# A decoder layer on eight cores: the last tile's FF1 partly unnormalised, its last scalings in wide pieces, and norm sums of middle tiles from three bfloat16 terms

### What is the reference?

```python
D_MODEL = 1024; BATCH = 4; SEQ = 8192; D_FF = 4 * D_MODEL; EPS = 1e-6

def rmsnorm(x, g):
    xf = x.astype(jnp.float32)
    xf = xf * lax.rsqrt(jnp.mean(xf * xf, axis=-1, keepdims=True) + EPS)
    return xf.astype(x.dtype) * g

def reference(x, mem, g_mix, w_in, ..., w_out, g_ffn, w_ff1, w_ff2, g_final):
    h = rmsnorm(x, g_mix[i])
    proj = h @ w_in[i]                       # q, k, v, u, qm
    ...
    y = jnp.concatenate([y_attn, y_pool, y_mem], axis=-1)
    x = x + y @ w_out[i]
    h2 = rmsnorm(x, g_ffn[i])
    a = jax.nn.relu(h2 @ w_ff1[i])
    x = x + (a * a) @ w_ff2[i]
    return rmsnorm(x, g_final)
```

### What does the change do?

Three things are edited.

- In the middle tiles (the second to the seventh of a core's own), the sum of squares of the norm before FF1, and that of the norm before the input projections of the tile after the next where there is one, are split into three bfloat16 terms by two ScalarE copies and two VectorE subtractions. The sum over partitions is then three bfloat16 matmuls instead of one float32 one. Twelve sums are touched: six before FF1 and six before input projections (the latter issued in the first to the sixth own tile). The stat before FF1 moves from position 11 to 13. The K evictions of the third own tile and the later ones move from VectorE to ScalarE.
- In the last tile, the first eight FF1 groups read activations with the gain alone and are multiplied by the reciprocal root later; the other 24 read normalised ones. `late` goes.
- At the end, the square of the last chunk of the last part goes to a second float32 matmul instead of being added on VectorE, and the part is scaled in three wide VectorE operations, each with one store, instead of eight operations on VectorE and GpSimd with eight stores.

```diff
+        ones_b = sb("ones_b", [128, 128], BF16)
...
+            def splits(self, two):
+
+                (ta, bta), (tb, btb) = [(t_[:, 0:TOK].bitcast(BF16), b_) for t_, b_ in two]
+                t = [(ta[:, 0:TOK], bta), (ta[:, TOK:2 * TOK], bta), (tb[:, 0:TOK], btb)]
+
+                def high(i):
+                    T.op("act", lambda: nc.scalar.copy(out=t[i][0], in_=self.acc), reads=self.b_acc, writes=[t[i][1]])
+
+                def rest(i):
+                    out, b_ = (self.acc, self.b_acc) if i == 0 else (t[2][0], [btb])
+                    T.op("dve", lambda: nc.vector.tensor_tensor(out=out, in0=self.acc, in1=t[i][0], op=ALU.subtract),
+                         reads=[t[i][1]] + self.b_acc, writes=b_)
+                    if i == 1:
+                        self.terms = t
+                return [lambda: high(0), lambda: rest(0), lambda: high(1), lambda: rest(1)]
+
             def stat(self):
                 m_, bm_ = next_mm()
-                mm_ops(m_[:, 0:self.n], bm_, [(ones[:], self.acc, [b_ones] + self.b_acc)])
+                if self.terms is None:
+                    mm_ops(m_[:, 0:self.n], bm_, [(ones[:], self.acc, [b_ones] + self.b_acc)])
+                else:
+                    mm_ops(m_[:, 0:self.n], bm_, [(ones_b[:], t_, [b_ones, b_]) for t_, b_ in self.terms])
...
-                    evac("dve" if j > NHALO else "act", KT[:, ol, slot * TOK:(slot + 1) * TOK], m_, [bm_], [b_KT[slot]])
+                    evac("dve" if j == NHALO + 1 else "act", KT[:, ol, slot * TOK:(slot + 1) * TOK], m_, [bm_], [b_KT[slot]])
...
-                R += [(Pbuf[i][:].rearrange("p h t -> p (h t)").bitcast(F32), [b_P[i]]) for i in range(NPB)]
-                R += [(val[:], b_val), (den[:], b_den)]
...
-                        if late is not None:
-                            T.op("dve", lambda: nc.vector.tensor_tensor(out=r_, in0=r_, in1=late.acc, op=ALU.mult),
-                                 reads=late.b_acc, writes=br_)
                         T.op("dve", lambda: nc.vector.tensor_tensor(out=aT[:, a_, :], in0=r_, in1=r_, op=ALU.mult),
                              reads=br_, writes=[b_aT[a_]])
 
-                    if late is None:
-                        held.append(finish)
-                    elif f_ < 4:
-                        st.setdefault("finish", []).append(finish)
-                    else:
-                        for g in st.pop("finish", []):
-                            g()
-                        finish()
+                    held.append(finish)
...
             def ff2_part(part, d, lo, hi):
 
                 def f():
+                    release()
...
-            if last:
-                side = [(d + 1.2, lambda d=d: ln2.gain(d)) for d in range(8)]
-                side += [(d + 1.5, lambda d=d: ln2.square(d)) for d in range(8)]
-            elif first:
+            if first or last:
                 raw2 = LN(X[j % 2], b_X[j % 2], G_FFN, hT, b_hT, ACC[0])
-                side = [(len(tail[0:1]) + d + 1.2, lambda d=d: raw2.gain(d)) for d in range(8)]
-                side += [(len(tail[0:1]) + d + 1.5, lambda d=d: ln2.square(d)) for d in range(8)]
+                o = len(tail[0:1]) if first else 0
+                side = [(o + d + 1.2, lambda d=d: raw2.gain(d)) for d in range(8)]
+                side += [(o + d + 2.3, lambda d=d: ln2.square(d)) for d in range(8)]
             else:
                 side = [(d + 2, lambda d=d: ln2.square(d)) for d in range(8)]
-                side += [(11, ln2.stat)] + [(12 + 0.5 * k, lambda k=k: ln2.norm(k)) for k in range(8)]
+                if first:
+                    side += [(11, ln2.stat)] + [(12 + 0.5 * k, lambda k=k: ln2.norm(k)) for k in range(8)]
+                else:
+                    side += list(zip((9.3, 9.8, 10.3, 10.8), ln2.splits(SQ)))
+                    side += [(13, ln2.stat)] + [(13.6 + 0.6 * k, lambda k=k: ln2.norm(k)) for k in range(8)]
...
+                    side += list(zip((24, 25, 26, 28), a2.splits(SQ)))
                 side += [(44, lambda j=j: load_x("pool", (j + 1) % 2, xr[j + 1 - NHALO]))]
+            if first or last:
+                side += [(1.5, ln2.stat)] + [(2.4 + 0.6 * k, lambda k=k: ln2.norm(k)) for k in range(8)]
...
-                    side += [(48 + 8 * i + d + 1, lambda d=d, fl=fl: fl.square(d)) for d in range(8)]
+                    side += [(48 + 8 * i + d + 1, lambda d=d, fl=fl: fl.square(d))
+                             for d in range(8 if i + 1 < len(PARTS) else 7)]
...
+                    if i + 1 == len(PARTS):
+                        end = {}
+
+                        def square7(fl=fl):
+                            i_ = cnt["sq"] % len(fl.sq)
+                            cnt["sq"] += 1
+                            end["s"] = (fl.sq[i_][0][:, 0:fl.n], fl.sq[i_][1])
+                            T.op("act", lambda: nc.scalar.activation(out=end["s"][0], in_=fl.x3[:, 7, :], func=AF.Square),
+                                 reads=[fl.b_x[7]], writes=[end["s"][1]])
+
+                        def stat7(fl=fl):
+                            m_, bm_ = next_mm()
+                            mm_ops(m_[:, 0:fl.n], bm_, [(ones[:], fl.acc, [b_ones] + fl.b_acc),
+                                                        (ones[:], end["s"][0], [b_ones, end["s"][1]])])
+                            fl.rstd(m_, bm_)
+
+                        def finish(k0, k1, q, sem, fl=fl, i=i, lo=lo, hi=hi):
+                            x4 = fl.x3[:, k0:k1, :]
+                            T.op("dve", lambda: nc.vector.tensor_tensor(
+                                out=x4, in0=x4, in1=fl.acc.unsqueeze(1).to_broadcast([128, k1 - k0, fl.n]), op=ALU.mult),
+                                reads=fl.b_acc, writes=fl.b_x[k0:k1])
+                            T.dma(q, sem, outd[n_own - 1][:, k0:k1, lo:hi], xl[:, k0:k1, lo:hi], reads=fl.b_x[k0:k1])
+
+                        side.append((48 + 8 * i + 8, square7))
+                        tail_out = [stat7] + [lambda a_=a_: finish(*a_) for a_ in (
+                            (0, 3, "sp", last_sem[0]), (3, 6, "act", last_sem[1]), (6, 8, "sp", last_sem[2]))]
+                        continue
...
-                run(stage_K(j, ln2, PARTS), side)
+                run(stage_K(j, PARTS, raw=(ln2, hT, b_hT, 8)), side)
```

More of the change, by code:

```diff
@@ L246, in build_nc @@
         T.op("dve", lambda: nc.vector.memset(ones[:], 1.0 / D), writes=[b_ones])
+        T.op("dve", lambda: nc.vector.memset(ones_b[:], 1.0 / D), writes=[b_ones])
         T.op("act", lambda: nc.scalar.activation(out=sq[0][:, 0:1], in_=ones[:, 0:1], func=AF.Square),
@@ L420, in __init__ @@
                 self.sq = SQ_HALO if early == "halo" else SQ_EARLY if early else SQ
-                self.first = None
+                self.first = self.terms = None
             def square(self, k):
@@ L909, in build_nc, with stage_K @@
         b_last = [bufs(f"last{i}_", 8) for i in range(len(PARTS))]
-        def stage_K(j, late=None, parts=None, raw=None):
+        def stage_K(j, parts=None, raw=None):
             xi, bxi = X[j % 2], b_X[j % 2]
@@ L1294, in build_nc @@
                 side += att_side(j + 1, 1.76, 4) if first else att_side(j + 1, 1.875)
-                if first:
-                    side += [(1.5, ln2.stat)] + [(2.4 + 0.6 * k, lambda k=k: ln2.norm(k)) for k in range(8)]
                 pst = pool_steps(j + 1)
@@ L1301, in build_nc @@
                     side += ln_side(a2, 10 if first else 6.2, 2, 33.5, 35.2, 1.2)
+                    side += list(zip((24, 25, 26, 28), a2.splits(SQ)))
                 side += [(44, lambda j=j: load_x("pool", (j + 1) % 2, xr[j + 1 - NHALO]))]
+            if first or last:
+                side += [(1.5, ln2.stat)] + [(2.4 + 0.6 * k, lambda k=k: ln2.norm(k)) for k in range(8)]
             if last:
-                side += [(1.5, ln2.stat)]
                 xl = X[j % 2]
@@ L1327, in build_nc @@
                     outs += [lambda n_=n_, k=k, put=put: put(n_, k) for n_, k in enumerate(order)]
[L1328 to L1333, removed]
+                    at = 48 + 8 * i + 10
+                    side += [(at, outs[0])] + [(at + 0.5 + 0.7 * n_, f) for n_, f in enumerate(outs[1:9])]
+                    side += [(at + 2.5 + 0.7 * n_, f) for n_, f in enumerate(outs[9:])]
                 if f_ is not None:
```

### What did one profiled run look like?

One profiled execution on the slowest core, in us unless ns is written; L12 is line 12 of the kernel. 1 busy time (PEld: TensorE's weight loads), 2 busy tenths in 40 slices (PEclk: granted clock), 3 DMA queues, 4 the chain that ended last, 5 costly groups with the idle time before them and its releaser, 6 DMA issues.

```text
span 1559.6 us, 28054 instructions; the slowest of 8 cores (1547.4 to 1559.6 us)
## 1 busy us (share of the span) xinstructions
PE 1504.7 (96%) x9578; PEld 759.5 (49%) x9743; DVE 939.6 (60%) x1427; ACT 748.3 (48%) x1146; POOL 143.2 (9%) x198
## 2 busy tenths in 40 slices
PE   7989989999999999999999999999999999999997
PEld 3445535544554445554455445554455444554446
DVE  4686566664665647655566647556466555556665
ACT  6658664534544354542645335443536335444125
POOL 2011110101101110001000010001000000100001
PEclk9999999999999999999999999999999999999999
DMA  9798698758869568777557583346635383433642
GB/s 287 202 281 219 137 184 153 148 152 282 164 166 208 171 232 188 180 194 234 185 162 202 171 290 117 145 146 214 230 109 184 114 257 110 174 128 133 212 172 74
DMA packets 47418, 285.04 MB, mean 183 GB/s; under 512 B 6192, under 2 KB 11440, under 8 KB 15920
## 3 DMA queue, kind: packets, MB, share of 16 engines
q1 hardware_dynamic: 30480, 179.34, 33.8%
q0 software_dynamic: 15504, 103.62, 29.1%
q10 hardware_dynamic: 1296, 0.29, 0.1%
HBM read 283.55 MB, written 46.92 MB: 212 GB/s over the span
## 4 chain that ended last, share of the span: by engine, by line
PE 86%; DMA 6%; issue 3%; DVE 2%; ACT 2%; ACTq 0%; DVEq 0%; POOL 0%; SPq 0%; POOLq 0%
PE mm L406 73%; PE ob L804 7%; PE sc L779 4%; DMA ring<-wall 3%; DMA wscratch<-ring 1%; DMA colr<-acc 1%; PE sc L672 1%; DMA X<-xh 1%; DVE acc L437 0%; ACT P L427 0%; PE sc L406 0%; PE mm L1135 0%; ACT Vd L568 0%; ACT sq L427 0%; DVE X L1013 0%
## 5 line engine op out<-in xcount | busy, mean ns | idle before, releaser
L406 PE MATMUL mm<-aT,ring 128*128 128x512 bf16 (+2 forms) x2150 | 453.4, 361 | 16.9 <-DMA ring<-wall 6.7
L406 PE MATMUL mm<-h2T,ring 128*128 128x512 bf16 x1980 | 458.5, 379 | 9.6 <-issue 8.3
L781 ACT ACTIVATE P<-sc 128x1024 bf16<-128x1024 f32 x256 | 247.7, 1021 | 190.8 <-PE sc L779 189.8
L406 PEld LDWEIGHTS mm<-aT,ring 128*128 128x128 bf16 x2208 | 201.6, 98 | 213.8 <-issue 16.2
L406 PEld LDWEIGHTS mm<-h2T,ring 128*128 128x128 bf16 x2048 | 191.2, 98 | 222.9 <-issue 12.8
L786 DVE TENSOR_TENSOR P<-P,E 128x1024 bf16<-128x1024 bf16 x224 | 156.1, 701 | 190.7 <-ACT P L781 190.7
L950 ACT ACTIVATE rt<-mm 128x512 f32<-128x512 f32 x226 | 134.8, 596 | 212.6 <-PE mm L406 168.4
L963 DVE TENSOR_TENSOR aT<-rt 128x512 bf16<-128x512 f32 x224 | 161.7, 736 | 72.4 <-ACT rt L950 70.4
L427 ACT ACTIVATE sq<-X 128x512 f32<-128x512 f32 (+2 forms) x196 | 118.3, 610 | 137.3 <-DVE X L992 86.9
L406 PE MATMUL mm<-hT,ring 128*128 128x512 bf16 x659 | 146.3, 379 | 0.9 <-ACT P L950 0.2
L804 PEld LDWEIGHTS ob<-P,Vd 128*128 128x128 bf16 x1664 | 112.7, 98 | 52.3 <-issue 4.4
(11 more groups left out here) (143 smaller groups left out, 1036.7 us busy)
## 6 DMA issues: line engine op xcount, KB each, us to landing
ring<-wscratch SPq DMA_DIRECT2D x125, 1024.0 KB, 5.9
ring<-wall POOLq DMA_DIRECT2D x43, 1024.0 KB, 10.2
wscratch<-ring SPq DMA_DIRECT2D x21, 1024.0 KB, 6.0
X<-xr POOLq DMA_DIRECT2D x16, 1024.0 KB, 11.5
out<-X POOLq DMA_DIRECT2D x14, 1024.0 KB, 10.4
X<-xh POOLq DMA_DIRECT2D x12, 1024.0 KB, 15.0
X<-xh SPq DMA_DIRECT2D x6, 1024.0 KB, 16.1
vscratch<-Vd POOLq DMA_DIRECT2D x24, 192.0 KB, 8.1
```

What stands on the lines that cost most here:

```text
L406: T.op("pe", lambda: nc.tensor.matmul(out_ap, lhsT=l, rhs=r, start=(i == 0), stop=(i == n - 1)), reads=rd, writes=[b_out], mark=(i == n - 1))
L781: T.op("act", lambda: nc.scalar.activation(out=P_[:], in_=s_[:], func=AF.Exp, scale=0.125), reads=[bs_], writes=[bP_])
```

### How fast was the old version?

| quantity | before |
|---|---|
| median time | 1560.46 us (three runs, 1559.82 to 1602.95) |
| the profiled execution | 1560.62 us; its trace spans 1559.6 us, the eight cores 1547.4 to 1559.6 us |
| TensorE (PE) busy | 1504.7 us, 96% |
| VectorE (DVE) busy | 939.6 us, 60% |
| ScalarE (ACT) busy | 748.3 us, 48% |
| PE busy in 600 to 700, 1000 to 1100 and 1200 to 1300 us | 98.4, 98.8 and 99.1 us |
| DVE busy in 1440 to 1480 and 1480 to 1520 us | 27.0 and 24.5 us of 40 |
| ACT copy or ReLU of 128x512 float32 | 0.60 us |
| DVE addition of 128x512 float32 (L992) | 0.69 us |
| DVE addition of 128x128 float32 (L437) | 0.29 us |

### What happened to the run time?

About level: a run takes 0.2% less time than it did.

The changed kernel takes 1556.36 us, against 1559.88 us for the kernel before in the same series (12 runs each); the ratio is 0.998, with a 95% interval of 0.9972 to 0.9988. Three executions of the kernel before and one of the changed one (1602 us and more) were in the chip's slower state, and the ratio leaves them out. That is 3 to 4 us off, where 7.7 us off were forecast by the sum and 7 us by the likeliest time. The time itself lies inside the stated range, but the saving is only about half of what was forecast.

What follows compares the result with a forecast made beforehand. The prediction took TensorE, busy for 96% of the span, to set the pace. Savings of 4.4 + 2.2 + 1.1 = 7.7 us, some of it to be lost, made 1553.5 us the likeliest time, with a range of 1550 to 1558.

Steps and rivals of the forecast that it cites:

- the likeliest time: Whole kernel: 1553.5 us, the sum of 7.7 us saved with some of it expected to be lost.
- the stated range: Whole kernel: 1550 to 1558 us; chance of a time within 2% of the kernel before 0.97.
- Middle tiles: Twelve float32 norm sums on TensorE become three bfloat16 matmuls each: 6 x 0.44 + 6 x 0.30 = 4.4 us saved.
- The sum before FF1: Output projection, middle tiles: float32 sum of 1.10 us becomes three matmuls of 0.66 us, 0.44 us saved six times.
- The 1.10 us: Output projection: TensorE time of a float32 norm sum, read from the profile row 521.84 to 522.94.
- The sum beside attention: Beside attention: float32 sum of about 0.96 us becomes three matmuls of 0.66 us, 0.30 us saved six times.
- The counter-case: Six tiles: K evictions and copies make ScalarE free the projection accumulators late, 0.3 us at some 40 groups; about 1565 us.
- The waits of the last tile: FF1 to FF2: TensorE's two waits for VectorE's squaring nearly all go, 2.2 us, with one VectorE pass for 24 groups.
- the 1.31 us wait: Last tile, FF1 to FF2: first of TensorE's two waits for VectorE's squaring, expected to go nearly entirely.
- the 0.91 us: Last tile, FF1 to FF2: second of TensorE's two waits for VectorE's squaring, expected to go nearly entirely.
- The end: Kernel's end: last square on TensorE 0.4 us, three wide scalings 0.4 us, three stores perhaps 0.3 us; 1.1 us saved.

### Why was the prediction wrong by half?

The main cause: the group that follows a norm sum in the projection stage is held by the eviction of the group ahead of the sum (the copy that frees its accumulator), and not by the sum's matmuls. There are two projection accumulators and the sum takes one of them. Take the slot, the time from the sum's start to the next group's start. From the sum's start, 0.25 us pass until the eviction begins, it takes 0.59 us, and 0.15 us later the next group starts: 0.99 us, as long as the sum costs less. With three bfloat16 matmuls (0.65 us) the slot measured 0.99 us, with two of them it still measured 0.99 us, and with three in a third, otherwise idle accumulator it measured 0.65 us. That one edit took a middle tile from 179.98 to 179.65 us, 2.0 us over six tiles, and the kernel from 0.998 of the time before to 0.996 (1552.3 us, against 1558.7 us for the kernel before in the same series).

Point by point. The parts that were forecast measured 1.6, 2.04 and 0.35 us; less some 0.1 us that the last tile lost elsewhere, that is 3.8 us, where 7.7 us were forecast.

- **Middle tiles, forecast 4.4 us, measured about 1.6 us. This step failed.** It priced the split sum at the difference of the matmuls' times, 0.44 us in the output projection and 0.30 us beside attention, six times each.
  - The sum before FF1 was to save 0.44 us in each of six tiles and saved 0.05 us (1.04 to 0.99 us; the seventh tile, which has this sum only, went from 179.40 to 179.34 us). The 1.10 us that it was to save from had been read from the wrong sum, that of the previous tile's final norm, which the change leaves alone. The right row shows 1.04 us. By that row the term would have been 0.38 us. The larger error was to take such a slot for the cost of the matmuls. Of the 1.04 us about 0.86 us is the sum, by four times the 0.216 us of a neighbouring matmul; the rest was in all likelihood already a wait for the V eviction, which the profile of before shows ending 0.14 us ahead of the next group.
  - The sum beside attention was to save 0.30 us and saved 0.21 us. Float32 costs four passes and the three terms three, so one pass of 0.216 us goes; the other 0.09 us of the slot belongs to the step to the attention scores and stays (a plain group of eight matmuls takes 1.82 us there instead of 1.73 us). The Trainium skill, page "FP8 and Floating Point Precision", section "TensorE Precision Notes", says that true float32 takes four passes through the array; the trace agrees, with 0.95 us for float32, 0.74 us for three terms and 0.53 us for two, in the same place.
- **ScalarE as the risk.** The counter-case was that the moved K evictions would make ScalarE late. With them back on VectorE a middle tile was 0.12 us longer (180.10 us), so the move helped, 0.7 us over six tiles, less 0.24 us that the last tile's output projection gives back. The counter-case had named the right resource, the two accumulators, but blamed the engine for what the number of accumulators does. Splitting the sum without that move would have made the projection stage 0.07 us slower than before (slot 1.11 us against 1.04 us).
- **The waits of the last tile, forecast 2.2 us, measured 2.04 us at the two turns.** The reading was right: one VectorE pass of 0.69 us a group instead of two removed the 1.31 us wait and left 0.18 of the 0.91 us. The tile up to the last matmul gained 2.3 to 2.4 us in all: the first FF2 half another 0.16 us beyond its wait, and the chain of the last statistic 0.45 us, less 0.25 us lost in the output projection and 0.05 us in FF1. With the middle tiles put back as before, this gain was unchanged in total (134.5 us against 134.6 us). The losses of 0.25 and 0.05 us are no part of the forecast; the first is gone when K is evicted on VectorE, and its reason stays open.
- **The end, forecast 1.1 us, measured about 0.35 us.** The forecast had three terms: 0.4 us for the last square summed by a matmul, 0.4 us for three wide scalings and 0.3 us for three stores instead of eight. The first came (0.45 us, the one counted in the last tile above). The other two failed. The wide scalings freed VectorE 0.5 us sooner (1.36 us, which is also what the forecast's own 0.69 us per 512 columns gives, 1.4 us and not 1.5), and still the wide form cost 0.2 us: with eight small stores instead, the stretch from the last matmul to the end was 5.24 us instead of 5.43 us. The last of the three stores landed only 0.07 us sooner than the last of the eight (4.74 against 4.81 us after the last matmul), since a large store takes 2.1 to 2.4 us to land and a small one 1.7 us. And the program checks eight semaphores at its end, of which the three stores signal three: the five idle checks on SyncE, 0.05 us each, stand behind the last landing, 0.68 us from there to the end instead of 0.43 us. The forecast had no term for either. The Trainium skill, page "DMA: Bandwidth & Descriptors", section "Rules for kernel authors", advises to coalesce many small transfers into one large one; the trace agrees as far as it goes: three times the bytes landed in 2.1 to 2.3 us instead of 1.7 us, and the last landing came 0.07 us sooner; the loss came behind it.

That a slot of TensorE counts in full, since it is the busiest engine, was right for its own time, as the experiment with a third accumulator shows (0.34 us saved in the slot, 0.33 us in the tile). It was wrong to apply it before asking what else keeps the next group waiting.

### What carries over to other kernels?

Before you price a shorter matmul group, ask what releases the group behind it: with two accumulators that is the eviction of the group ahead, so a short insert (a norm sum) saves only down to that eviction's time, and belongs in an accumulator of its own. The start-to-start distance on a busy TensorE contains such waits without naming them; compare it with the count of matmuls times the rate of their neighbours. At the very end of a kernel, follow the last store to its landing, not only the engine that feeds it, and then count what the program still checks behind that landing: whoever merges stores should take their semaphores out of the closing checks too.

### What did the runs show of the hardware?

- A float32 sum of 512 columns takes the time of four bfloat16 matmuls. Beside attention the slots are 0.95, 0.74 and 0.53 us for float32, three and two bfloat16 matmuls; less the 0.09 us of the step to the attention scores, 0.86, 0.65 and 0.44 us, against 4, 3 and 2 times 0.216 us.
- A semaphore check that has nothing to wait for takes 0.05 us of SyncE: behind the last landing stand 13 of them in the changed kernel (0.65 us of the 0.68 us to the end) and eight with eight small stores (0.40 of 0.43 us).
- In an undisturbed stretch the eight cores repeat a 180 us tile within 0.02 us, run after run, while the times of the whole changed kernel spread over 3 us (1554.99 to 1558.14 us). An effect of 0.05 us a tile, 0.3 us over six tiles, can so be read from one trace.
